# A causal mask added by TensorE, and attention heads projected ahead of the recurrence's heads

### What does this kernel compute?

```python
# 256 prompt tokens and 8 sample tokens share the weights: 264 columns. All float32.
u = rmsnorm(h, g_mix); proj = u @ w_in            # q | f | i | out-gate (4 heads of 128), q | k | v (8 heads of 64), forget
# HGRN2: S_t = diag(f_t) S_{t-1} + k_t v_t^T, o_t = S_t^T q_t, in chunks over the prompt, one step per sample
o_h = head_rmsnorm(o_h, g_hg_out) * silu(out_gate)
# FoX prompt attention, causal
s = q @ k.T * scale + c[:, None] - c[None, :]
s = where(key_pos <= q_pos, s, -inf); o_f = softmax(s) @ v
# FoX sample attention: each of 8 samples over its 16 pages (128 rows x 8 heads x 64) of cache_k, cache_v, plus itself
s_past = q . k_past * scale + c_new + suffix_sum(logf_past)
o_f = softmax([s_past, s_new]) @ [v_past, v]
o_f = head_rmsnorm(o_f, g_fox_out)
h = h + concat(o_h, o_f) @ w_out
h = h + MoE(rmsnorm(h, g_mlp))                     # softmax router, top 4 of 32 experts, 12 MB of weights each
h = h + sigmoid(h @ w_ple_gate) * (p @ w_ple);  y = rmsnorm(h, g_final)
```

### Which lines change?

TensorE adds the causal mask to the prompt's scores (identity times mask, into the same PSUM group) in place of two adds per head on VectorE. The rows of the samples' own forget values are made by one VectorE product in place of a copy there and a select on GpSimd between two chunks of key products. The spread queries alternate between two PSUM banks, and TensorE waits for key reductions ahead of each. `snew` moves to another bank. The attention heads become the first group that is normed and projected, from within the list and behind the last value product; the recurrence's heads are squared one by one and come second. The list's estimates are changed, and block 2 is taken ahead of the forget logits.

```diff
@@ heads(0) is now the attention, heads(1) the recurrence
-        sq4, rs4 = (arena_at(4 * NT * i, 4 * NT).rearrange("p (c t) -> p c t", c=4) for i in range(2))
-        NORM_BANKS = (0, 1, 5, 6)
+        sq4 = (arena_at(3712, 4 * NT).rearrange("p (c t) -> p c t", c=4), proj[:, HF:HF + 4, :])
+        rs4 = (arena_at(3712 + 4 * NT, 4 * NT).rearrange("p (c t) -> p c t", c=4), proj[:, HQ:HQ + 4, :])
+        NORM_BANKS = ((3, 2, 4, 3), (0, 1, 5, 6))
+        OUT_BANKS = ((2, 4), (0, 1))
...
@@ the list of steps
-        QUARTER, TQ = 3.6, 38.0
+        QUARTER, TQ, SLOWER = 3.6, 38.0, 1.12
...
+        for m in range(4):
+            work(QUARTER, "block", 2, m)
         work(3.7, "ff_mm")
-        work(QUARTER / 2, "block", 2, 0, 0)
-        work(QUARTER / 2, "block", 2, 0, 1)
         work(0.0, "ff_a")
-        work(QUARTER, "block", 2, 1)
+        work(QUARTER, "block", 3, 0)
         work(0.0, "ff_b")
-        work(QUARTER, "block", 2, 2)
+        work(QUARTER, "block", 3, 1)
         work(0.0, "ff_c")
-        work(QUARTER, "block", 2, 3)
+        work(QUARTER, "block", 3, 2)
...
+                if p == "b" and h:
+                    work(0.0, "hg_sq", h - 1)
-                if p == "d" and h == 1:
+                if p == "d" and h == 0:
                     work(0.0, "w_out")
-        work(3.0, "norm_a", 0)
-        work(3.0, "norm_b", 0)
-        for m in range(KC):
-            work(2.0, "out_mm", m)
-            if m:
-                work(0.0, "out_add", m - 1)
-        work(0.0, "out_add", KC - 1)
-
-        PAGES, MUL = [], 4.7
+
+        PAGES, MUL = [], 5.1
         for b in range(B):
             if b >= 2:
-                PAGES.append((TQ + 4 * MUL * (b - 1) + 2.0, "seq_q", b))
+                PAGES.append((TQ + 5.5 + MUL * (4 * (b - 1) + 1.5), "seq_q", b))
...
-        PAGES.append((T_SOFT + 14.0 + 2.5 * NCHUNK + 2.0, "v_sum"))
+        T_OUT = T_SOFT + 14.0 + 2.5 * NCHUNK + 2.0
+        PAGES.append((T_OUT, "v_sum"))
+        PAGES.append((T_OUT + 3.0, "norm_a", 0))
+        PAGES.append((T_OUT + 6.0, "norm_b", 0))
+        for m in range(KC):
+            PAGES.append((T_OUT + 22.0 + 4.0 * m, "out_mm", m))
+            PAGES.append((T_OUT + 25.0 + 4.0 * m, "out_add", m))
...
             STEPS.append(step)
-            now += cost
+            now += cost * SLOWER
@@ GpSimd
-            def new_forget_rows():
-                gp.wait_ge(S("dve_stage"), AT["lnew_cp"])
-                lv = lf_new.rearrange("p h (b g) -> p h b g", b=B)
-                keep(lv, 0, 1, [[0, FH], [-1, B], [0, NPG]], ALU.is_equal, 0.0)
-                gp.nop().then_inc(S("pool_stage"), once("pool_stage", "lnew_ok"))
...
-                if j == LNEW_AT:
-                    new_forget_rows()
@@ TensorE
             def seq_q(b):
-                if b:
-                    pe.wait_ge(S("qb_ok"), b)
-                mm(bank[2][:, :], negsel[:, b, :], q_rows, start=True, stop=True).then_inc(S("qb_mm"), 1)
+                if b == 1:
+                    pe.wait_ge(S("rt_ok"), 1)
+                if b >= 2:
+                    pe.wait_ge(S("qb_ok"), b - 1)
+                    pe.wait_ge(S("k_used"), 4 * (b - 1))
+                mm(bank[Q_BANKS[b % 2]][:, :], negsel[:, b, :], q_rows, start=True, stop=True).then_inc(S("qb_mm"), 1)
...
                     mm(bank[6][:, a:a + n], qh[:, i * P:(i + 1) * P], kh_[:, 0:n], start=True, stop=False,
-                       tile_position=(o, 0))
-                    m = mm(bank[6][:, a:a + n], negsel[:, h, :], c_T[:, 0:n], start=False, stop=True)
+                       tile_position=(o, 0), skip_group_check=True)
+                    mm(bank[6][:, 2 * i * P:(2 * i + 1) * P], ident[:, :], cmask[:, :], start=False, stop=False,
+                       skip_group_check=True)
+                    m = mm(bank[6][:, a:a + n], negsel[:, h, :], c_T[:, 0:n], start=False, stop=True,
+                           skip_group_check=True)
...
@@ TensorE, behind the list
+            norm_a(1)
             pe.wait_ge(S("h_ev"), KC)
-            pe.wait_ge(S("hs_ev"), 4)
             ple_t()
             pe.wait_ge(S("pT_ok"), 2)
-            norm_a(1)
@@ VectorE
-                CP(lf_new, bcast(lf_rows[0:B, 2, :], NPAGE)).then_inc(S("dve_stage"), once("dve_stage", "lnew_cp"))
+                one_row = ident[0:B, 0:B].unsqueeze(1).unsqueeze(3).broadcast_to([B, FH, B, NPG])
+                TT(lf_new.rearrange("p h (b g) -> p h b g", b=B), one_row,
+                   lf_rows[0:B, 2, :].unsqueeze(2).unsqueeze(3).broadcast_to([B, FH, B, NPG]), M)\
+                    .then_inc(S("dve_stage"), once("dve_stage", "lnew_ok"))
...
-                for z_ in (logit_p[:, 0:P], logit_p[:, 2 * P:3 * P]):
-                    d(TT(z_, z_, cmask[:, :], AD))
...
+            def hg_sq(h):
+                dve.wait_ge(S("hg_o_ev"), h + 1)
+                out = heads(1)[:, h, :]
+                TT(sq4[1][:, h, :], out, out, M).then_inc(S("hg_sq"), 1)
+                TT(out, out, proj[:, HG + h, :], M).then_inc(S("mix_gated"), 1)
...
-            dve.wait_ge(S("fo_ev"), 1)
-            norm_a(1)
+            hg_sq(HH - 1)
             norm_b(1)
```

More of the change, by code:

```diff
@@ L167, in hybrid_layer_kernel @@
         STAGES = {
-            "pool_stage": ["const_a", "const_b", "const_c", "const_d", "lnew_ok", "bup_ok", "codes_ok"],
+            "pool_stage": ["const_a", "const_b", "const_c", "const_d", "bup_ok", "codes_ok"],
             "pe_stage": ["g_ready", "qnat_mm", "ff_mm", "lfn_mm", "snew_mm", "st_o", "lgT_mm", "lg_mm", "rk_mm", "tot_mm"],
             "act_stage": ["lb_exp", "ff_exp", "ff_ln", "snew_ok", "hf_sig", "st_o_ev", "lgT_ok", "gT_ok"],
-            "dve_stage": ["lb_in", "q_nat", "ff_na", "ff_w", "lf_one", "lfT_ok", "lf_nat", "lnew_cp", "c8_ok",
+            "dve_stage": ["lb_in", "q_nat", "ff_na", "ff_w", "lf_one", "lfT_ok", "lf_nat", "lnew_ok", "c8_ok",
                           "qk_new", "fkv_nat", "f_ok", "stz_zero", "tot_ok", "list_ok", "moe_done"],
@@ L225, in square_of @@
             return arena_at(NT * c, NT) if k == 0 else sq[:, (k + c) % 2, :]
-        sq4, rs4 = (arena_at(4 * NT * i, 4 * NT).rearrange("p (c t) -> p c t", c=4) for i in range(2))
-        NORM_BANKS = (0, 1, 5, 6)
+        sq4 = (arena_at(3712, 4 * NT).rearrange("p (c t) -> p c t", c=4), proj[:, HF:HF + 4, :])
+        rs4 = (arena_at(3712 + 4 * NT, 4 * NT).rearrange("p (c t) -> p c t", c=4), proj[:, HQ:HQ + 4, :])
+        NORM_BANKS = ((3, 2, 4, 3), (0, 1, 5, 6))
+        OUT_BANKS = ((2, 4), (0, 1))
         UN_BANKS = (0, 1, 5, 6, 7, 2)
         def heads(k):
-            base = (HI, FQ)[k]
+            base = (FQ, HI)[k]
             return proj[:, base:base + 4, :]
@@ L335, in hybrid_layer_kernel @@
         work(0.0, "outs")
-        HALVES = [(QUARTER / 2, "block", n, m, k) for n in range(3, NB) for m in range(4) for k in range(2)]
+        HALVES = [(QUARTER / 2, "block", n, m, k) for n in range(3, NB) for m in range(4) for k in range(2)
+                  if (n, m) not in ((3, 0), (3, 1), (3, 2))]
         FOX = []
@@ L398, in hybrid_layer_kernel @@
         STEPS += [e[1:] for e in PAGES]
-        LNEW_AT = 10
+        Q_BANKS = (2, 4)
         def run(parts):
@@ L742, in snew_mm @@
                 pe.wait_ge(S("pool_stage"), AT["const_c"])
+                pe.wait_ge(S("dve_stage"), AT["lf_nat"])
                 for c in range(FC):
-                    m = mm(bank[4][:, 0:B], hsel[:, c, :, :].rearrange("p r h -> p (r h)"), qk_new[:, c, :],
+                    m = mm(bank[3][:, 64:64 + B], hsel[:, c, :, :].rearrange("p r h -> p (r h)"), qk_new[:, c, :],
                            start=c == 0, stop=c == FC - 1)
@@ L750, in suffix @@
                 pe.wait_ge(S("nat_ev"), 5 + q)
-                pe.wait_ge(S("pool_stage"), AT["lnew_ok"])
+                pe.wait_ge(S("dve_stage"), AT["lnew_ok"])
                 hs = slice(4 * q, 4 * q + 4)
@@ L794, in soft_new @@
                 pe.wait_ge(S("qb_ok"), B)
+                pe.wait_ge(S("k_used"), NCHUNK)
                 for i in range(2):
@@ L925, in norm_a @@
             def norm_a(k):
-                pe.wait_ge(S("hs_ready"), k + 1)
                 for c in range(4):
-                    mm(bank[NORM_BANKS[c]][:, 0:NT], pair_ones[:, :] if k else ones[:, :], sq4[:, c, :],
+                    if k:
+                        pe.wait_ge(S("hg_sq"), c + 1)
+                    else:
+                        pe.wait_ge(S("hs_ready"), 1)
+                    if k == 0 and c == 3:
+                        pe.wait_ge(S("hs_ev"), 1)
+                    mm(bank[NORM_BANKS[k][c]][:, 0:NT], ones[:, :] if k else pair_ones[:, :], sq4[k][:, c, :],
                        start=True, stop=True).then_inc(S("hs_mm"), 1)
@@ L939, in out_mm @@
                 for c in range(4):
-                    last = mm(bank[q % 2][:, 0:NT], w_out_sb[:, 4 * k + c, m_ * P:(m_ + 1) * P], heads(k)[:, c, :],
```

(37 more changed lines are left out.)

### What does the profiler show before the change?

How to read it: one execution, slowest core, us unless ns; L and a number is a source line. 1 busy time by engine, 2 the same in 40 slices (tenths; PEclk the granted TensorE clock), 3 DMA queues, 4 the chain that set the end, 5 groups by cost and what they waited for, 6 DMA issues and landing times.

```text
span 1550.5 us, 17913 instructions
## 1 busy us (share of the span) xinstructions
PE 1273.3 (82%) x6429; PEld 602.3 (39%) x6429; DVE 473.3 (31%) x814; ACT 217.4 (14%) x426; POOL 196.8 (13%) x183
## 2 busy tenths in 40 slices
PE   6962878565695999989889889888888898898787
PEld 5641545332384344333233333333333332333346
DVE  2468677643446111120111102102101201111223
ACT  1210121112113011011011011010110110110111
POOL 4779654040000000000000000000000000000000
PEclk9976789557897899999999999999999999999999
DMA  9491657349932799999999999999999999999940
GB/s 323 154 316 65 231 176 246 100 139 392 397 150 109 295 419 418 416 417 418 419 416 418 419 417 417 418 419 416 419 419 417 417 419 419 415 419 418 416 183 28
DMA packets 130762, 516.63 MB, mean 333 GB/s; under 512 B 13650, under 2 KB 18563, under 8 KB 96835
## 3 DMA queue, kind: packets, MB, share of 16 engines
q1 hardware_dynamic: 120914, 501.65, 81.2%
q10 hardware_dynamic: 9664, 13.94, 2.6%
q0 software_dynamic: 144, 0.52, 0.1%
HBM read 511.54 MB, written 4.53 MB: 333 GB/s over the span
## 4 chain that ended last, share of the span: by engine, by line
PE 37%; DMA 24%; SPq 21%; DVE 11%; issue 3%; ACT 2%; POOL 1%; DVEq 0%; ACTq 0%; POOLq 0%
DMA ring<-in_w_up_dram 23%; SPq L484 10%; PE bank L1066 7%; PE bank L1097 7%; SPq L488 7%; PE bank L690 6%; PE bank L1041 3%; DVE arena L1634 2%; SPq L452 2%; PE bank L940 2%; PE bank L1169 2%; DVE arena L1568 1%; POOL ring L623 1%; PE bank L657 1%; ACT proj L1399 1%
## 5 line engine op out<-in xcount | busy, mean ns | idle before, releaser
L1066 PE MATMUL bank<-ring,proj 128*64 128x512 f32 x2112 | 491.5, 599 | 77.9 <-DMA ring<-in_w_up_dram 76.3
L1066 PEld LDWEIGHTS bank<-ring,proj 128*64 128x64 f32 x2112 | 138.2, 136 | 424.6 <-DMA ring<-in_w_up_dram 220.0
L1901 DVE TENSOR_SCALAR arena<-bank 128x512 f32<-128x512 f32 x33 | 22.8, 692 | 775.4 <-PE bank L1075 775.4
L1097 PE MATMUL bank<-ring,arena 128*64 128x512 f32 x1056 | 238.7, 605 | 6.6 <-ACT arena L1414 6.6
L623 POOL TENSOR_TENSOR ring<-ring,arena 128x512 f32<-128x512 f32 x128 | 159.7, 1283 | 66.9 <-ACT arena L1255 41.9
L1097 PEld LDWEIGHTS bank<-ring,arena 128*64 128x64 f32 x1056 | 74.0, 139 | 149.3 <-issue 140.8
L690 PE MATMUL bank<-uT,ring 128*128 128x264 f32 x448 | 117.7, 419 | 3.8 <-DVE uT L1487 3.0
L690 PEld LDWEIGHTS bank<-uT,ring 128*128 128x128 f32 x448 | 89.4, 205 | 28.9 <-issue 12.1
L1410 ACT ACTIVATE arena<-arena 128x512 f32<-128x512 f32 x33 | 20.8, 630 | 562.5 <-DVE arena L1901 562.5
L1568 DVE TENSOR_REDUCE arena<-ring 128x32 f32<-128x2048 f32 x32 | 72.6, 2277 | 18.9 <-POOL ring L623 18.6
L1119 PE MATMUL bank<-arena 128*128 128x264 f32 (+1 forms) x272 | 67.0, 393 | 2.6 <-ACT arena L1420 2.6
(11 more groups left out here) (341 smaller groups left out, 985.6 us busy)
## 6 DMA issues: line engine op xcount, KB each, us to landing
ring<-in_w_up_dram SPq DMA_DIRECT2D x264, 1024.0 KB, 20.7
ring<-in_w_down_dram SPq DMA_DIRECT2D x132, 1024.0 KB, 23.7
ring<-in_cache_k_dram SPq DMA_DIRECT2D x128, 256.0 KB, 4.5
ring<-in_cache_v_dram SPq DMA_DIRECT2D x128, 256.0 KB, 7.2
ring<-in_w_in_dram SPq DMA_DIRECT2D x5, 2048.0 KB, 16.3
ring<-in_w_in_dram ACTq DMA_DIRECT2D x2, 2048.0 KB, 12.8
ring<-in_w_out_dram ACTq DMA_DIRECT2D x1, 4096.0 KB, 19.4
ring<-in_w_ple_gate_dram SPq DMA_DIRECT2D x2, 2048.0 KB, 9.9
```

The source lines that it names most:

```text
L1066: last = mm(bank[q][64 * hf:64 * hf + 64, :], x_slots[:, k, 64 * u:64 * u + 64], ring[:, k, q * 1024 + hf * 512:q * 1024 + hf * 512 + 512] ...
L1097: last = mm(bank[4][at:at + 64, :], hidden_T[:, (kk % 4) * P + (kk // 4) * 64:(kk % 4) * P + (kk // 4) * 64 + 64], ring[:, 8 + kk // 2, (k ...
```

### How fast was the old version?

| what | value |
| --- | --- |
| median of 3 runs | 1555.51 us (1554.81 to 1556.76) |
| profiled execution: its own time, its span | 1552.22 us, 1550.5 us |
| busy: TensorE, VectorE, ScalarE, GpSimd | 1273.3, 473.3, 217.4, 196.8 us |
| slices 6 to 10 (194 to 388 us), DMA | 176, 246, 100, 139, 392 GB/s |
| slices 11 to 14 (388 to 543 us), DMA | 397, 150, 109, 295 GB/s |
| slices 15 to 38 (543 to 1473 us), DMA | 415 to 419 GB/s |
| GpSimd's key products (L623) | 128 x 1283 ns |
| mask adds of the prompt attention (L1634) | 16 x 2378 ns, 38.1 us |
| logits of the router begin | 474.87 us |

### What was expected?

Expert weight streaming sets the end; ahead of it, GpSimd's key products, VectorE's reductions and softmaxes, and value pages are tied by one fixed order. A gain of 45 less 11 is 34 us: 1521 us, range 1502 to 1546.

### What happened to the run time?

New time over old: 0.9899, so faster.

The changed kernel takes 1538.29 us (median of 4, 1533.78 to 1545.81), against 1555.16 us in the same comparison (1551.65 to 1556.76): a ratio of 0.9899, interval 0.9866 to 0.9933. That is 16.9 us faster, half of the 34 us that were forecast. The profiled execution is the slowest of the four (1545.81 us, span 1544.0 us), 6.4 us under the profiled one before, so its stretches show where time moved and not the whole of the gain. Where a stretch is named "before" it is that of the profiled execution before (1552.22 us, span 1550.5 us).

The account below looks back on a forecast made before the run.

Parts of the forecast that it names:

- The mask add goes, and its 28.56 us with it: Prompt attention on VectorE: the mask add that held it 28.56 us goes, with seven later pairs of about 1 to 2 us.
- strongest way to the slow side: VectorE starved again at another operation on SBUF operands: 45 us vanish, 11 us stay, 1566 us; chance of slower 0.08.
- TensorE waits about 8 us for GpSimd's select: Before the prompt attention: TensorE no longer waits for the select, which ends at 107.0, perhaps 8 us of its order.
- GpSimd's products end near 220 and the softmax begins near 240: Key products end near 220 instead of 252 us; the sample softmax begins near 240 instead of 288.6 us.
- four waits of GpSimd, 34 us: Key products: waits of 9.72, 7.98, 6.34 and 10.22 us, laid to VectorE's stall and the late order, go.
- The value products take as long: Behind the sample softmax: value pages take as long as before, so their last product moves from 419.3 by some 45 us.
- The attention's norm behind the last value product costs 11 us, and the recurrence is done by then: Behind the last value page: the attention heads' norm adds about 11 us; the recurrence, probably done, covers little of it.
- Whatever moves the router moves the end by as much: From about 500 us: expert weights stream at 416 to 419 GB/s, untouched, so the end moves as the router does.

### Why was the prediction right in its direction and twice too large?

**The main cause.** The kernel is faster mainly because VectorE is no longer held behind GpSimd in the first prompt attention head. In the kernel before, one VectorE operation of that head stood 28.56 us, until GpSimd's unbroken run of key products ended, and that hold was on the path to the sample softmax. In the changed kernel no operation of the head takes over 2 us. What the hold costs was shown by itself: with one wait added to the kernel before, so that GpSimd pauses 1.41 us at that place, it takes 1532.6 instead of 1554.0 us, 21.5 us less. The whole change brings 16.9 us (1538.3 against 1555.2). So the end of the hold can pay for the whole gain, and the rest of the change brings nothing on top that is clear of the noise. That it does so in the changed kernel too is argued from these two results; the long hold was not put back there.

The profiled executions say where the two differ:

| kernel | sample softmax begins | from there to the end of the span |
| --- | --- | --- |
| before | 288.6 | 1261.9 |
| before, pause added | 271.6 | 1260.3 |
| changed, old order and old estimates | 277.9 | 1263.8 |
| changed, old estimates | 276.3 | 1273.8 |
| changed | 267.2 | 1276.8 |
| changed, old order | 255.9 | 1275.9 |

The change wins 21.4 us ahead of the softmax and loses 14.9 behind it. Either the new order of the heads or the new estimates is enough to lose 10 to 12 us behind it. The changed kernel was profiled in its slowest execution (1545.8 us), the variant with the old order in its fastest (1533.5 us), so the softmax of a faster execution of the changed kernel lies probably ahead of 267.2. In that slowest execution a scaling of VectorE late in the key products is held for 6.58 us; in the two variants profiled at 1533.5 and 1538.5 us (recurrence first; mask adds back) no such scaling takes over 1.5 us. That this makes the difference fits, but wasn't shown.

**"The mask add goes, and its 28.56 us with it": wrong in the cause.** With the mask on TensorE as the only edit, the kernel took 1549.3 us, and the hold passed to a negation of 128x2 numbers (26.95 us). With the mask adds back on VectorE in the changed kernel it took 1542.3 us, with adds of 2.0 us a pair in the first head. What counted was not which operation was there but that it met a run of GpSimd. The prediction named this as its strongest way to the slow side and priced it at 1566 us; it came true for the mask alone, not for the whole change, where the first head came at 131.1 us, behind GpSimd's pause at 129.1 us. That the head fell behind that pause was in no term of the forecast, so that the hold went as forecast is luck in part. Which part of the change keeps the head out of the hold isn't settled to one: with the old front of the list a hold of 10.61 us came back at no cost in time (1538.8 us), since the head also came 12 us sooner; and with the old estimates the hold did not come back though GpSimd's run went on past the head.

**"TensorE waits about 8 us for GpSimd's select": wrong.** With the select taken away alone, the kernel took 1554.9 us and the first head began at 119.4 instead of 119.8 us.

**"GpSimd's products end near 220 and the softmax begins near 240": mis-sized, and this is the step that made the gain twice too large.** The products ended at 237.6, 14.3 us sooner and not 32, and the softmax began at 267.2, 21.4 us sooner and not 48. The prediction took four waits of GpSimd, 34 us, for a result of the stall, though one of them (9.72 us) ended with a transfer of key pages and the others with queries; and it let the softmax move 16 us more than the products without a reason. After the change GpSimd still waits 29.6 us for queries, since each is placed in the one order of steps and TensorE comes to it late; with the pause added to the kernel before there is a wait of 14.94 us too. Removing the hold alone moved the softmax by 17.0 us.

**"The value products take as long": off by 7 us.** They start 30.8 us sooner but end only 23.7 us sooner. The first three chunks now stand between steps of the samples' recurrence, and the value pages' transfers start slowly: 114 and 292 GB/s from 300 to 310 and 310 to 320 us, against 189 and 393 from 330 to 340 and 340 to 350 us before the change.

**"The attention's norm behind the last value product costs 11 us, and the recurrence is done by then": the norm's price right, the condition wrong.** With the old estimates the stretch from the last value product to the logits is 65.7 us with the attention first and 55.6 us with the recurrence first, and the kernel takes 1550.1 and 1540.3 us: the norm costs 10 us. But with the new estimates the recurrence was not done: its last head ends at 408.1 us, 12.5 us behind the last value product, and the stretch became 72.2 us instead of 55.5: 16.7 us lost, not 11. There the order no longer matters beyond the noise, since the last head holds up either group: the changed kernel with the recurrence first took 1542.1 us.

**"Whatever moves the router moves the end by as much": right.** From the logits to the end of the span there are 1075.6 us before and 1076.2 us after.

So the sum had 45 us of gain and 11 of loss. In the profiled executions it was 30.8 us up to the first value product, and 23.8 us were given back behind it, which leaves 7; the medians, with a changed kernel 7.5 us faster than its profiled execution, have 16.9. The estimates and the order gain nothing together: with both as before, the changed kernel takes 1540.3 us, within 2 us of the 1538.3 us with both new. With the recurrence first, old and new estimates give 1540.3 and 1542.1 us; with the attention first, 1550.1 and 1538.3 us.

### What carries over to other kernels?

A small VectorE operation that takes tens of microseconds in one place, and ends with another engine's run, is not costly itself: here moving it to another engine moved the hold to a neighbour, and the thing to change is the run, where one wait placed well gave at least as much as the whole rework. When a list of steps is laid out anew, look at what stands behind the last transfer of the stretch: a unit that becomes first in line but needs that transfer exposes its whole chain there. And time that an engine waits for a late step in a fixed order is not won by freeing that engine sooner.

### What did the runs show of the hardware?

While GpSimd multiplied, two kinds of VectorE's operations waited for it: sums of two tensors in SBUF, and scalings from SBUF to SBUF. The maxima over one tensor in SBUF did not (0.29 and 0.41 us in each of the 8 heads of the changed kernel), nor did the scalings out of PSUM (0.35 us in each). Mostly the wait is about one product: scalings of the probabilities took 1.3 to 1.4 us beside GpSimd and 0.29 or 0.35 us otherwise. That is as the Trainium skill has it ("SBUF — State Buffer", section "Who interferes with whom"): GpSimd and such operations share a pair of ports under an exclusive lock, held for a whole instruction. But at some places the wait ran through the rest of GpSimd's run, over 22 products of 1.22 us in one case, and ended with it each time:

| kernel | VectorE held until | GpSimd's run ends |
| --- | --- | --- |
| before | 151.37 | 151.21 |
| mask on TensorE alone | 151.13 | 151.09 |
| changed, old front of the list | 133.96 | 133.94 |
| changed, at 231.12 us | 237.70 | 237.61 |

For these holds the measurement goes beyond the rule of one instruction. A run without a pause is not enough for one: with the old estimates in the changed kernel GpSimd worked unbroken from 80.2 to 151.5 us, and the first head, from 133 us on, was not held. Why one request waits one product and another all of them was not found.

Whether the hold of 28.56 us is there in every execution of the kernel before isn't known. Its shortest executions (1528.9 to 1530.9 us) lie close to the 1531 to 1537 us with the pause added; that these are executions without the hold fits, but no trace of one was taken.
